# Moving the SBUF buffers of a two-block transformer kernel onto multiples of 1024 bytes

**Trace summary.** How to read it: one execution, slowest core, us unless ns; L and a number is a source line. 1 busy time by engine, 2 the same in 40 slices (tenths; PEclk the granted TensorE clock), 3 DMA queues, 4 the chain that set the end, 5 groups by cost and what they waited for, 6 DMA issues and landing times.

```text
span 1729.2 us, 33961 instructions
## 1 busy us (share of the span) xinstructions
PE 1522.8 (88%) x14270; PEld 1310.1 (76%) x14270; DVE 867.4 (50%) x1251; ACT 659.0 (38%) x869; POOL 143.7 (8%) x188
## 2 busy tenths in 40 slices
PE   9999999999999999999999999799997655656468
PEld 8999899988988989998899899688974332323234
DVE  5765456646566545665677689866631010101011
ACT  5445455434445434553565845535441000000001
POOL 5800000000000000000106002141010000000000
PEclk9999999999999999999999999999999778787779
DMA  8765656674652856766455254003899999999995
GB/s 253 240 220 175 192 151 192 204 261 165 228 190 99 278 187 173 203 195 212 139 161 158 79 166 147 26 27 99 323 390 421 430 430 432 429 431 430 430 434 249
DMA packets 238193, 417.13 MB, mean 241 GB/s; under 512 B 13730, under 2 KB 213993, under 8 KB 228073
## 3 DMA queue, kind: packets, MB, share of 16 engines
q1 hardware_dynamic: 237881, 414.62, 66.6%
q10 hardware_dynamic: 176, 0.53, 0.1%
HBM read 414.07 MB, written 1.06 MB: 240 GB/s over the span
## 4 chain that ended last, share of the span: by engine, by line
issue 48%; PE 41%; DVE 4%; POOL 4%; ACT 3%; DMA 1%; DVEq 0%; POOLq 0%; SPq 0%; ACTq 0%
PE bank L429 5%; PE bank L430 4%; PE bank L431 4%; PE bank L445 2%; PE bank L447 2%; PE bank L446 2%; PE bank L1919 2%; PE bank L1074 1%; PE bank L1076 1%; PE bank L1075 1%; PE bank L761 1%; POOL ang L913 1%; PE bank L457 1%; PE bank L458 1%; PE bank L459 1%
## 5 line engine op out<-in xcount | busy, mean ns | idle before, releaser
L250 DVE TENSOR_TENSOR w_lo<-w_raw,w_hi 128x2048 fp32r<-128x2048 f32 (+2 forms) x178 | 401.9, 2261 | 245.5 <-ACT w_hi L243 241.9
L243 ACT ACTIVATE w_hi<-w_raw 128x2048 fp32r<-128x2048 f32 (+2 forms) x178 | 333.9, 1880 | 147.8 <-DMA w_raw<-in_ffn_w_down_dram 51.6
L429 PE MATMUL bank<-h_hi,w_hi 128*128 128x256 f32 x1168 | 327.2, 280 | 6.0 <-DVE h_lo L639 3.8
L430 PE MATMUL bank<-h_lo,w_hi 128*128 128x256 f32 x1168 | 326.2, 279 | 0.0
L431 PE MATMUL bank<-h_hi,w_lo 128*128 128x256 f32 x1168 | 326.2, 279 | 0.0
L429 PEld LDWEIGHTS bank<-h_hi,w_hi 128*128 128x128 f32 x1168 | 221.8, 190 | 7.4 <-issue 7.2
L2799 PE MATMUL bank<-w_exp_four,xeT 128*32 128x256 f32 x1600 | 132.6, 500 | 101.8 <-DMA w_exp_four<-in_w_up_dram 60.6
L430 PEld LDWEIGHTS bank<-h_lo,w_hi 128*128 128x128 f32 x1168 | 219.8, 188 | 0.0
L431 PEld LDWEIGHTS bank<-h_hi,w_lo 128*128 128x128 f32 x1168 | 219.5, 188 | 0.0
L2799 PEld LDWEIGHTS bank<-w_exp_four,xeT 128*32 128x32 f32 x1600 | 67.2, 142 | 166.5 <-issue 87.6
L2932 ACT ACTIVATE sg<-bank 128x256 f32<-128x256 f32 x16 | 6.1, 384 | 391.5 <-PE bank L2799 391.5
(11 more groups left out here) (530 smaller groups left out, 3075.8 us busy)
## 6 DMA issues: line engine op xcount, KB each, us to landing
w_exp_four<-in_w_up_dram SPq DMA_DIRECT2D x13, 4096.0 KB, 33.7
w_exp_four<-in_w_down_dram SPq DMA_DIRECT2D x13, 4096.0 KB, 33.5
w_exp_four<-in_w_gate_dram SPq DMA_DIRECT2D x12, 4096.0 KB, 33.4
w_raw<-in_ffn_w_gu_dram SPq DMA_DIRECT2D x88, 512.0 KB, 4.9
w_raw<-in_w_in_dram SPq DMA_DIRECT2D x54, 512.0 KB, 4.8
w_mod<-in_w_mod_dram SPq DMA_DIRECT2D x24, 1024.0 KB, 7.5
w_raw<-in_ffn_w_down_dram SPq DMA_DIRECT2D x44, 512.0 KB, 4.4
w_raw<-in_mem_w_kv_dram SPq DMA_DIRECT2D x32, 512.0 KB, 4.5
```

The costliest lines, as they stand in the source:

```text
L243: e.activation(whi[slot][:, 0:w], raw[slot][:, 0:w], ACT.Copy).then_inc(S["hi_ready"], 1)
L250: e.tensor_tensor(wlo[slot][:, 0:w], raw[slot][:, 0:w], whi[slot][:, 0:w].bitcast(F32), ALU.subtract).then_inc(S["lo_ready"], 1)
L429: e.matmul(dst, whi[slot][:, lo:hi_], bh[:, k, :], start=begin, stop=False)
L430: e.matmul(dst, whi[slot][:, lo:hi_], bl[:, k, :], start=False, stop=False)
```

**Timings so far.**

- median of 3 runs: 1735.88 us (1733.99 to 1738.99)
- profiled execution: 1731.01 us, span 1729.2 us
- mean granted TensorE clock: 0.946
- PE, VectorE, ScalarE, GpSimd busy: 88%, 50%, 38%, 8% of the span
- DMA: 417.13 MB, mean 241 GB/s

**Computes.**

```python
def first_block(x, mem, positions, ...):
    cos, sin = rope_cos_sin(positions)
    for l in range(DEPTH):
        h = rms_norm(x, norm_mix[l])
        if l < N_A:
            x = x + short_conv_mixer(h, conv_w_in[l], conv_w[l], conv_w_out[l])
        else:
            x = x + moba_attention(h, moba_w_q[j], moba_w_o[j], cos, sin, k_blk, v_blk, k_mean)
        x = x + mem_cross_attention(rms_norm(x, norm_mem[l]), rms_norm(mem, norm_memkv[l]), ...)
        x = x + swiglu(rms_norm(x, norm_ffn[l]), ffn_w_gu[l], ffn_w_down[l])
...
def expert_choice_ffn(h, w_router, w_gate, w_up, w_down):
    aff = jax.nn.softmax((h @ w_router).astype(jnp.float32), axis=-1)
    gate, idx = lax.top_k(aff.transpose(0, 2, 1), cap)
    xe = jnp.take_along_axis(h, idx_flat[..., None], axis=1).reshape(bsz, N_EXPERTS, cap, d)
    hid = jax.nn.silu(jnp.einsum('becd,edf->becf', xe, w_gate)) * jnp.einsum('becd,edf->becf', xe, w_up)
    ye = jnp.einsum('becf,efd->becd', hid, w_down) * gate[..., None].astype(h.dtype)
...
        x = x + gt1 * (merged @ w_out[l])
        h = rms_norm_2(x, g_ffn[l]) * (1.0 + sc2) + sh2
        x = x + gt2 * expert_choice_ffn(h, w_router[l], w_gate[l], w_up[l], w_down[l])
    return rms_norm_2(x, g_final)
```

**Change tried.** The frequency column invf, eight bytes a partition, moves from behind a_lo to ahead of rope1. After it the next place is rounded up to a multiple of 1024 bytes. Everything from rope1 to a_lo, and all that is placed by offset from these, lies 64 bytes higher; F0 and all that is placed from it lies 32 bytes higher. No instruction is added, removed or put elsewhere in its queue.

```diff
--- before.py
+++ after.py
@@ -136,6 +136,8 @@
     neg_half = place("neg_half", [P, 4], F32)
     eps = place("eps", [P, 4], F32)
     swap1 = place("swap1", [ROT, ROT], F32)
+    invf = place("invf", [P, 2], F32)
+    top[0] = (top[0] + 1023) // 1024 * 1024
     rope1 = place("rope1", [ROT, 2, SEQ], F32)
     rope2 = place("rope2", [P, 2, SEQ], F32)
     x = place("x", [P, TT, D], F32)
@@ -145,7 +147,6 @@
 
     a_hi = place("a_hi", [P, FT, SEQ], F32R)
     a_lo = place("a_lo", [P, FT, SEQ], F32R)
-    invf = place("invf", [P, 2], F32)
     F0 = top[0]
```

**Effect.** New time over old: 1.011, so slower.

The changed kernel took 1755.57 us (median of 6 runs, 1750.73 to 1760.09) against 1737.99 us for the kernel before (6 runs, 1733.99 to 1739.96): ratio 1.011, 95% interval 1.009 to 1.0129. It is slower by about 18 us. The profiled execution took 1750.83 us, with a span of 1749.1 us and a mean granted clock of 0.945.

The account below looks back on a forecast made before the run. The prediction took TensorE as the bound up to about 1250 us, then the expert weights. Its terms (TensorE 0, VectorE at most 2 us, DMA 0 to 1) summed to 0 to 3 us less: 1735.0 us, range 1729 to 1740.

Parts of the forecast that it names:

- The bound: Around the moved buffers: TensorE binds up to about 1250 us, then the expert weights, arriving at 424 to 437 GB/s.
- TensorE: Matmuls at L429 and L445, operands swapped, both take 280 ns, weight loads 190 and 188 ns; expected 0 from the move.
- The shared area: F0 moves by 32 bytes; its 512-column VectorE operation takes 712 ns against about 691 on ring buffers, 3% at most.
- VectorE: Operations on moved buffers: an offset costs 3% at most of 69 us, so at most 2 us less, more likely nothing.
- DMA: Expert stage: every fourth 4 MB transfer goes to moved a_hi/a_lo, no slow stretch seen; 0 to 1 us less.
- The sentence on the other side: Whole kernel: faster, 1730 us or a little less, is likelier; slower (0.08) needs a buffer collision or later clock fall.

**Why the prediction was wrong.**

The main cause of the loss is the pace of TensorE's steady stream of matmuls. The weight ring starts on multiples of 1024 bytes; before, the features h and a lay 64 bytes below that, and a matmul of 256 columns started every 113.3 or 117.8 ns in the steady stages. The change put weights and features at the same address modulo 256 bytes, and one started every 120.0 ns: in the second layer's SwiGLU 419 matmuls instead of 443 ran in 50 us, with TensorE busy all the time at full clock in both. The same matmul comes 20.4 us later once 8400 of the 14270 have run, and stays about 20 us late to the end.

- The bound. The prediction said that TensorE binds up to about 1250 us and the expert weights after it. That held, and it is why nearly all of the loss arrived: the last matmul on the ring started 21.3 us later (1268.4 to 1289.7), and the expert stage took much the same time as before (436.3 and 435.2 us).

- TensorE. The prediction put this term at 0, since the matmuls with h at L429 and those with a at L445 both take 280 ns. This is the step that failed. The first have h as the stationary operand and weights as the moving one, the second have the weights stationary and a moving, and the prediction read this as a comparison of an operand off a multiple of 1024 with one on it. But both groups pair an operand on such a multiple with one 64 bytes below it, so their distance was the same 64. The two equal numbers said nothing about a distance of 0, which no matmul of the ring with h or a had before. They were also lengths of single matmuls, which overlap, and not the time from one start to the next. Over the starts in the two traces, 5039 matmuls with h went from 116.4 to 119.9 ns on average (17.8 us) and 1903 with a from 115.1 to 120.0 (9.3 us); 526 of 512 columns went from 229.0 to 226.8 (1.2 us less). That makes 26 us on the engine, and 21.3 us of it reached the end of the stage; the profiled spans differ by 19.9 us and the medians by 17.6.

- Whether the distance does it, and not the new addresses, was tested. With the whole layout of before moved up by 64 bytes, so that h and a have the addresses of the changed kernel but the ring has moved with them, the time was that of before (1736.72 us, ratio 1.0005, 0.9982 to 1.0029). With the features and the shared area of the changed kernel 256 bytes higher against the ring it stayed slow at a constant 120 ns (1753.58 us, ratio 1.0098, 1.0081 to 1.0114). With h at its old distance of 64 bytes and a at 0, h's matmuls ran at 116.2 ns on average and a's at 120, in one program.

- Nor is it a collision with the other engines or the DMA. Where VectorE, ScalarE and GpSimd were idle and no DMA packet was under way from one start to the next, the matmuls with h still started every 116.5 ns before (94 starts) and every 120.0 ns after (130 starts).

- The shared area. It moved by 32 bytes, and moved alone it changed nothing (ratio 1.0006, 0.998 to 1.0033). The prediction gave it no cost beyond VectorE's small term, and that was right.

- VectorE. The prediction had at most 2 us less, more likely nothing. The operations kept their times (421 ns, 712 ns, 1749 against 1751 ns). Right, and of no effect.

- DMA. The prediction had 0 to 1 us less in the expert stage. The transfers kept 431 GB/s. Right, and of no effect.

- The sentence on the other side. Slower "would need a collision of buffers or a later clock fall, which no row points to", with a chance of 0.08. Rows did point at an open question: the stages of one and the same kernel ran the same kind of matmul, on the same buffers, at 427 in 50 us in the first layer and 443 in the second. A stream that starts a matmul every 118 ns in one stage and every 113 in another, with no wait and a full clock, is not at a fixed limit. The sign didn't name addresses as the cause, but it did say that something unseen sets the pace. It was in the trace and was not read.

The Trainium skill, page "SBUF — State Buffer", section "Who interferes with whom", says that TensorE has two independent read ports, one for the moving operand and one for the weight load, and that PE never waits on anyone. The Trainium skill, page "TensorE: Matmul & The Clock Gate", section "Step-by-step: what each phase is for", says that loading the next weights takes no read bandwidth from the running matmul. By these two statements one would expect a move of one operand to cost nothing. The measurement differs: moving one operand by 64 bytes against the other changed the pace by 2 to 6% (117.8 or 113.3 ns to 120.0), and it decides.

What stays open: that it is the weight load and the moving columns that get in each other's way is the natural reading, as both roles can be exchanged between h and the weights with the same effect; but no run had matmuls without weight loads beside them, so this is argued and not shown. What chooses between 113.3 and 117.8 ns at a distance of 64 bytes isn't known; the second layer's SwiGLU took the first in the kernel before and the second with the whole layout moved up by 64 bytes. The share of a is not settled either: with a alone at distance 0 the kernel should have lost up to 9 us by its pace against the trace of before, while the time rose by 3.5 us at most (1737.61 us, ratio 1.0006, 0.9992 to 1.002). Part of this lies in the trace of before, whose execution was among the short ones: with all at a distance of 64 bytes and the layout 64 bytes higher, matmul 8400 came 4.9 us later than in it, and with a alone at distance 0 it came 8.9 us later.

**What to carry to other kernels.**

Where TensorE streams float32 matmuls with no wait, the distance in SBUF between the stationary and the moving operand is a parameter of its own, and here 256 and 512 bytes acted as 0: rounding every buffer to a big power of two sets it to 0, which for matmuls of 256 columns was the slowest of the distances tried (120.0 ns, against 118.7 with the features 128 bytes above the ring's multiple, about 118 with them 32 bytes below and 113 to 118 with them 64 below). Judge it by the starts of successive matmuls or by their number in a window in which TensorE is busy throughout, not by the mean time of one, which moved by 4 ns of 280. And before two groups are compared to price a property, write down for both groups what both operands are: two cases that share the difference between their operands can't tell what that difference costs.

**What the runs showed that was not expected.**

- The pace of a steady stream of 256-column matmuls depends on the distance between its operands: 120.0 ns at 0 and 256 bytes, 118.7 at 128, about 118 at 32 bytes, 113.3 or 117.8 at 64. At 32 and 128 the starts follow a repeating pattern (115, 118, 121, 120, 119 ns at 128).
- A distance of 0 is not slow for every shape: the matmuls of 512 columns start every 226.8 ns at a distance of 0, every 229.0 at 64 and every 232.9 at 128. The groups of these in the SwiGLU, before and then after, became shorter too (395 to 390 ns, 392 to 389):

```profile
L1074 PE MATMUL bank<-w_hi,a_hi 128*128 128x512 f32 x176 | 69.4, 395 | 0.0
...
L1076 PE MATMUL bank<-w_hi,a_lo 128*128 128x512 f32 x176 | 69.0, 392 | 0.0
```

```profile
L1075 PE MATMUL bank<-w_hi,a_hi 128*128 128x512 f32 x176 | 68.6, 390 | 0.0
L1077 PE MATMUL bank<-w_hi,a_lo 128*128 128x512 f32 x176 | 68.5, 389 | 0.0
```

- At a distance of 64 bytes a stage can run at either of two paces: the second layer's SwiGLU at 113.3 ns in the kernel before and with the shared area alone moved, at 117.8 ns with the whole layout 64 bytes higher and with a alone at distance 0. Whether one program changes between them from one execution to the next is not shown, as each kernel has one trace; it may be behind part of the scatter (27 runs of the kernel before on one chip lay between 1723.15 and 1741.95 us).
